# The opening of the projection stage rebuilt in a hybrid attention and short-convolution block

### What does this kernel compute?

```python
D_MODEL, BATCH, SEQ = 2048, 4, 4096         # 8 query heads, 2 kv heads of 128, conv width 1024

def reference(x, norm_in, w_in, q_norm, k_norm, conv_w, conv_b, w_out, norm_final):
    tables = axial_rope_tables(S)
    split_idx = list(np.cumsum(SPLIT_SIZES)[:-1])
    h = x
    for layer in range(DEPTH):              # DEPTH = 1
        hn = rmsnorm(h, norm_in[layer])
        proj = jnp.einsum('bsd,de->bse', hn, w_in[layer])          # (B,S,6656)
        q, k, v, g_attn, cb, cc, cx, g_conv = jnp.split(proj, split_idx, axis=-1)
        attn = gqa_attention(q, k, v, q_norm[layer], k_norm[layer], tables) * jax.nn.silu(g_attn)
        conv = short_conv(cb, cc, cx, conv_w[layer], conv_b[layer]) * jax.nn.silu(g_conv)
        mixed = jnp.concatenate([attn, conv], axis=-1)             # (B,S,2048)
        h = h + jnp.einsum('bse,ed->bsd', mixed, w_out[layer])
    return rmsnorm(h, norm_final)

def rmsnorm(x, g):
    y = x * lax.rsqrt(jnp.mean(x * x, axis=-1, keepdims=True) + EPS)
    return y * g
```

### Which lines change?

The first stage's start is written out by hand as far as tile 5, and then the loop goes on from there.

- The norm row comes as one row of 8 KB instead of 128 copies (1 MB). TensorE spreads it with four matmuls of a row of ones, and ScalarE copies them into `GB`.
- The halo rows come with the features on the partitions, so tile 0 is no longer squared, scaled and transposed as the others are: one matmul with ones sums the squares, and VectorE makes `HH` directly.
- Tiles 1 to 4 are requested at once, tiles 4 and 5 into memory of `HN`'s last quarter, which is filled only by tiles 13 to 16. The K and V weights are requested once tile 3 has landed, the first convolution block right behind them, tile 5 after the second weight quarter, tiles 6, 7 and 8 after the fourth.
- K and V of tiles 1 to 4 are computed by weight quarters: for each quarter the four matmuls of each of the four tiles, into four PSUM banks. Convolution slot 0 follows, then tile 5's K and V.
- The work of ScalarE, VectorE and GpSimd is reordered to fit, and the constants are prepared later. Convolution blocks 1, 2 and 3 are requested after tile 6's norm factor and in rounds 7 and 8.

Left out of the diff: the removed case of two rows in the helpers with their counts shifted by one, the new semaphores, the constants' preparation, which is only moved into a function, and the host's rearrangement of the halo rows and the norm row.

```diff
-    x_halo = din("x_halo", [2, D])
+    x_halo = din("x_halo", [128, KC, 2])
+    gfm_d = din("gfm", [128, KC])
...
-    gin_d = din("gin", [128, D])
+    gin_d = din("gin", [1, D])
...
-    XH = flat_f32(PG[:, :, :])
+    HN3 = HN[:, 3, :, :].rearrange("p a b -> p (a b)").bitcast(F32)
+    XE = [HN3[:, 0:2048], HN3[:, 2048:4096]]
+    XH = QN[:, 0:32].rearrange("p (k c) -> p k c", k=KC)
+    GFM = QN[:, 32:48]
+    XHG = QN[:, 64:96].rearrange("p (k c) -> p k c", k=KC)
+    HSQ = QN[:, 128:160]
+    RH = QN[:, 192:194]
+    ONES = GT[:, 0, 0:128]
+    GROW = U[0:1, 0:2048]
...
     def x_buf(f):
-        return XH if f == HALO else XS[(f - 1) % 3]
+        if f in (4, 5):
+            return XE[f - 4]
+        return XS[f % 3 if f >= 6 else f - 1]
+
+    def x_prev(f):
+        return f - 5 if f <= 8 else f - 3
 
     def wait_x(eng, f):
-        if f == HALO:
-            eng.wait_ge(d_xh, 16)
+        if f in (4, 5):
+            eng.wait_ge(d_xe[f - 4], 16)
+        elif f < 4:
+            eng.wait_ge(d_x[f - 1], 16)
         else:
-            eng.wait_ge(d_x[(f - 1) % 3], 16 * ((f - 1) // 3 + 1))
-
-    def rows(f):
-        return 2 if f == HALO else 128
+            eng.wait_ge(d_x[f % 3], 16 * (f // 3))
...
             def load_x(f):
-                src, n = x_src(f)
-                if f >= 4:
-                    sp.wait_ge(v_hn, f - 2)
-                done = d_xh if f == HALO else d_x[(f - 1) % 3]
-                sp.dma_start(out=x_buf(f)[0:n, :], in_=src).then_inc(done, 16)
+                if f >= 6:
+                    sp.wait_ge(v_hn, x_prev(f))
+                if f in (4, 5):
+                    done = d_xe[f - 4]
+                else:
+                    done = d_x[f % 3 if f >= 6 else f - 1]
+                sp.dma_start(out=x_buf(f), in_=x_src(f)).then_inc(done, 16)
...
-            load_x(0)
-            load_x(1)
-            sp.dma_start(out=GB, in_=gin_d).then_inc(d_gb, 16)
-            load_x(2)
-            load_x(3)
+            sp.dma_start(out=GROW, in_=gin_d).then_inc(d_gb, 16)
+            sp.dma_start(out=XH, in_=x_halo).then_inc(d_xh, 16)
+            sp.dma_start(out=GFM, in_=gfm_d).then_inc(d_xh, 16)
+            for f in range(1, 5):
+                load_x(f)
...
             for dst, src in ((GQ[:, :], gq_d), (GK, gk_d), (CONVW, convw_d), (CONVB, convb_d)):
                 sp.dma_start(out=dst, in_=src).then_inc(d_const, 16)
-            for f in range(4, NFR):
+            load_tabk(0)
+            sp.wait_ge(d_wkv[1], 16)
+            load_x(5)
+            sp.wait_ge(d_wkv[3], 16)
+            for f in range(6, NFR):
                 load_x(f)
-                if f == 4:
-                    load_tabk(0)
                 if f == 6:
                     load_tabk(1)
...
+            def kv_quarter(f, c):
+                t = f - 1
+                if c == 0:
+                    pe.wait_ge(a_ht, f)
+                    pe.wait_ge(v_ht, f)
+                for kc in range(4 * c, 4 * c + 4):
+                    ins = pe.matmul(out=PS[:, t, :], lhsT=HN[:, 0, kc, t * 128:(t + 1) * 128],
+                                    rhs=WKV[:, kc, :], start=(kc == 0), stop=(kc == KC - 1))
+                if c == 3:
+                    ins.then_inc(s_kv, 1)
...
+            pe.wait_ge(p_one, 1)
+            pe.wait_ge(d_gb, 16)
+            for j in range(4):
+                pe.matmul(out=PS[:, j, :], lhsT=ONES[0:1, :], rhs=GROW[:, j * 512:(j + 1) * 512],
+                          start=True, stop=True).then_inc(s_gb, 1)
+            pe.wait_ge(v_hsq, 1)
+            pe.matmul(out=PS[:, 6, 0:32], lhsT=ONES, rhs=HSQ, start=True, stop=True).then_inc(s_hs, 1)
             pe.wait_ge(d_id, 16)
-            front_transposes(0)
-            for f in range(NFR):
+            for f in range(1, 4):
+                front_transposes(f)
+            pe.wait_ge(a_gb, 4)
+            for c in range(4):
+                pe.wait_ge(d_wkv[c], 16)
+                for f in range(1, 5):
+                    if c == 0 and f == 4:
+                        front_transposes(4)
+                    if c == 3 and f == 3:
+                        front_transposes(5)
+                    kv_quarter(f, c)
+            conv_project(0, range(KC))
+            for f in range(5, NFR):
+                if f == 5:
+                    kv_project(f)
                 if f + 1 < NFR:
                     if f - 1 in S1_HALO:
                         pe.wait_ge(v_halo, S1_HALO[f - 1] + 1)
                     front_transposes(f + 1)
-                if f > 0:
+                if f > 5:
                     kv_project(f)
                 if f in S1_HALO:
-                    pe.wait_ge(a_ht, f + 2)
+                    pe.wait_ge(v_hh, 1)
+                    pe.wait_ge(a_ht, f + 1)
+                    pe.wait_ge(v_ht, f + 1)
                     conv_halo(4 * S1_HALO[f] + CC, 4, 0)
                     conv_halo(4 * S1_HALO[f] + CX, 4, 2)
                 for n in s1_slots(f):
...
+            front_square(1)
+            for j in range(4):
+                act.wait_ge(s_gb, j + 1)
+                act.copy(out=GB[:, j * 512:(j + 1) * 512], in_=PS[:, j, :]).then_inc(a_gb, 1)
+            front_square(2)
+            front_square(3)
+            front_copy(1)
+            front_square(4)
+            front_copy(2)
+            front_copy(3)
+            front_copy(4)
+            front_square(5)
+            v_copy(0)
+            k_squares(0)
+            front_copy(5)
+            front_square(6)
+            for f in range(5, NFR):
...
-            front_ms(0)
+            dve.wait_ge(d_xh, 32)
+            dve.tensor_tensor(out=HSQ, in0=QN[:, 0:32], in1=QN[:, 0:32], op=ALU.mult).then_inc(v_hsq, 1)
             front_ms(1)
-            front_scale(0)
             front_scale(1)
-            front_copy(0)
-            for f in range(NFR):
-                if f + 2 < NFR:
+            front_ms(2)
+            front_scale(2)
+            front_ms(3)
+            front_copy(1)
+            front_scale(3)
+            front_ms(4)
+            front_copy(2)
+            front_scale(4)
+            dve.wait_ge(s_hs, 1)
+            ch(dve.tensor_reduce(out=RH, in_=PS[:, 6, 0:32].rearrange("p (k c) -> p c k", k=KC), axis=AX.X,
+                                 op=ALU.add))
+            ch_wait()
+            dve.tensor_scalar(out=RH, in0=RH, scalar1=1.0 / D, scalar2=EPS, op0=ALU.mult,
+                              op1=ALU.add).then_inc(v_hms, 1)
+            front_copy(3)
+            front_copy(4)
+            ch(dve.tensor_tensor(out=XHG, in0=XH, in1=GFM.unsqueeze(2).to_broadcast([128, KC, 2]), op=ALU.mult))
+            ch_wait()
+            dve.wait_ge(p_hpow, 1)
+            dve.tensor_tensor(out=HH[:, :, :], in0=XHG, in1=RH.unsqueeze(1).to_broadcast([128, KC, 2]),
+                              op=ALU.mult).then_inc(v_hh, 1)
+            constants()
+            front_ms(5)
+            front_scale(5)
+            qk_ms(0)
+            front_copy(5)
+            k_post(0)
+            front_ms(6)
+            front_scale(6)
+            for f in range(5, NFR):
...
+            pool.memset(ONES, 1.0).then_inc(p_one, 1)
             pool.dma_start(out=IDENT[:, :], in_=ident_d).then_inc(d_id, 16)
+            pool.memset(V1[:, :, :, 128:130], 2.0)
+            pool.memset(MHALF, -0.5).then_inc(p_init, 1)
+            pool.wait_ge(p_init, 1)
+            front_pow(1)
+            wait_x(pool, 3)
             for c in range(4):
                 pool.dma_start(out=WKV[:, 4 * c:4 * c + 4, :].rearrange("p k c -> p (k c)"),
                                in_=wkv_d[c]).then_inc(d_wkv[c], 16)
-            pool.memset(V1[:, :, :, 128:130], 2.0)
-            pool.memset(MHALF, -0.5).then_inc(p_init, 1)
-            pool.wait_ge(p_init, 1)
-            for f in range(2):
+            load_conv(0)
+            for f in range(2, 5):
                 front_pow(f)
-            for f in range(NFR):
+            pool.wait_ge(v_hms, 1)
+            pool.tensor_tensor(out=RH, in0=RH, in1=MHALF[:, 0:2], op=ALU.pow).then_inc(p_hpow, 1)
+            front_pow(5)
+            qk_pow(0)
+            front_pow(6)
+            load_conv(1)
+            for f in range(5, NFR):
                 if f + 2 < NFR:
                     front_pow(f + 2)
                 if f >= 3 and f % 2 == 1:
                     qk_pow((f - 3) // 2)
-                if f == 2:
-                    load_conv(0)
-                    load_conv(1)
-                if f == 5:
+                if f == 7:
                     load_conv(2)
-                if f == 6:
+                if f == 8:
                     load_conv(3)
```

More of the change, by code:

```diff
@@ L241, in build_program @@
         d_x = [sem("d_x%d" % i) for i in range(3)]
+        d_xe = [sem("d_xe0"), sem("d_xe1")]
         d_xh = sem("d_xh")
@@ L258, in build_program @@
         d_ot = sem("d_o_tr")
+        s_gb = sem("pe_gain_rows")
+        s_hs = sem("pe_halo_sum")
         s_tr = sem("pe_front_tr")
@@ L269, in build_program @@
```

(101 more changed lines are left out.)

13 lines of the change are left out of this document (2 added, 11 removed).

### What does the profiler show before the change?

One profiled execution on the slowest core, in us unless ns is written; L12 is line 12 of the kernel. 1 busy time (PEld: TensorE's weight loads), 2 busy tenths in 40 slices (PEclk: granted clock), 3 DMA queues, 4 the chain that ended last, 5 costly groups with the idle time before them and its releaser, 6 DMA issues.

```text
span 1536.5 us, 31886 instructions; the slowest of 8 cores (1532.6 to 1536.5 us)
## 1 busy us (share of the span) xinstructions
PE 1494.8 (97%) x12048; PEld 886.2 (58%) x12048; DVE 574.1 (37%) x1153; ACT 808.1 (53%) x1154; POOL 114.8 (7%) x172
## 2 busy tenths in 40 slices
PE   3899999999999999999999999999999999999997
PEld 2455555566666666666666666666666665444443
DVE  2777658413321243223321243123421232333334
ACT  3645343266666656666666566666666567111111
POOL 1111011100000000000000000000000011000000
PEclk9999999999999999999999999999999999999999
DMA  9854664202211311302311531130231147434342
GB/s 234 199 183 128 165 175 119 58 15 50 45 29 32 56 39 28 57 18 39 54 31 29 87 59 35 29 56 19 47 56 22 32 83 145 154 152 164 144 157 110
DMA packets 71544, 128.09 MB, mean 83 GB/s; under 512 B 47458, under 2 KB 49762, under 8 KB 63074
## 3 DMA queue, kind: packets, MB, share of 16 engines
q1 hardware_dynamic: 61460, 90.36, 20.1%
q0 software_dynamic: 9936, 35.69, 14.0%
HBM read 134.45 MB, written 16.78 MB: 98 GB/s over the span
## 4 chain that ended last, share of the span: by engine, by line
PE 94%; DMA 3%; DVE 1%; issue 1%; ACT 0%; POOL 0%; DVEq 0%; SPq 0%; POOLq 0%; ACTq 0%
PE PS L491 28%; PE PS L527 15%; PE PS L632 14%; PE PS L512 14%; PE PS L464 7%; PE PS L480 7%; PE PS L457 6%; PE PS L437 2%; DMA MIX<-x_own 1%; DMA QT<-QB 1%; DMA MIX<-gin 1%; DVE MIX L804 1%; PE PS L499 0%; DVE WR L1047 0%; DVE QN L824 0%
## 5 line engine op out<-in xcount | busy, mean ns | idle before, releaser
L748 ACT ACTIVATE PG<-PS,SMALL 128x1024 bf16<-128x1024 f32 x512 | 571.0, 1116 | 355.8 <-PE PS L512 350.0
L491 PE MATMUL PS<-HN,WR 128*128 128x512 bf16 x1792 | 444.0, 379 | 0.0
L527 PEld LDWEIGHTS PS<-V,PG 128*128 128x128 bf16 x4096 | 270.8, 98 | 100.4 <-issue 2.8
L527 PE MATMUL PS<-V,PG 128*128 128x129 bf16 x4096 | 316.6, 220 | 0.4
L491 PEld LDWEIGHTS PS<-HN,WR 128*128 128x128 bf16 x1792 | 174.2, 98 | 207.7
L632 PE MATMUL PS<-HN,MIX 128*128 128x512 bf16 x768 | 176.2, 379 | 0.0
L512 PE MATMUL PS<-QT,KT 128*128 128x512 bf16 x512 | 152.1, 379 | 1.0 <-DMA QT<-QB 1.0
L512 PE MATMUL PS<-OGQ,KT 128*128 128x512 bf16 x512 | 152.3, 379 | 0.0
L464 PEld LDWEIGHTS PS<-WQA,HN 128*128 128x128 bf16 x2048 | 122.3, 98 | 22.4
L480 PE MATMUL PS<-HN,WQA 128*128 128x512 bf16 x512 | 131.1, 379 | 0.0
L464 PE MATMUL PS<-WQA,HN 128*128 128x128 bf16 x2048 | 129.9, 219 | 0.0
(11 more groups left out here) (105 smaller groups left out, 1190.1 us busy)
## 6 DMA issues: line engine op xcount, KB each, us to landing
WR<-wcv POOLq DMA_DIRECT2D x28, 512.0 KB, 6.8
MIX<-x_own SPq DMA_DIRECT2D x11, 1024.0 KB, 9.4
MIX<-x_oth SPq DMA_DIRECT2D x11, 1024.0 KB, 7.6
WQA<-x_own SPq DMA_DIRECT2D x10, 1024.0 KB, 7.0
TAB<-tabq SPq DMA_DIRECT2D x32, 256.0 KB, 3.0
HN<-wout POOLq DMA_DIRECT2D x12, 512.0 KB, 13.6
WR<-x_own SPq DMA_DIRECT2D x6, 1024.0 KB, 4.8
WQA<-x_oth SPq DMA_DIRECT2D x5, 1024.0 KB, 8.5
```

The source lines that it names most:

```text
L491: ins = pe.matmul(out=PS[:, conv_bank(n), :], lhsT=WC[w_home(wi)][:, kc, :], rhs=HN[:, b, kc, :], start=(kc == 0), stop=(kc == KC - 1))
L527: ins = pe.matmul(out=PS[:, 4 + qt // 2, (qt % 2) * 256:(qt % 2) * 256 + 129], lhsT=PT[e % 3][:, i, qt * 128:(qt + 1) * 128], rhs=V1[:, h ...
L748: act.activation(out=PT[e % 3], in_=PS[:, 2 * (e % 2):2 * (e % 2) + 2, :], func=AF.Exp, bias=NEGB, scale=1.0).then_inc(a_ex, 1)
```

### How long did it take before?

| | before |
|---|---|
| median time | 1539.02 us |
| lowest and highest of 3 | 1538.37 and 1834.8 us |
| profiled execution | 1538.01 us, span of the slowest core 1536.5 us |
| spans of the 8 cores | 1532.6 to 1536.5 us |
| granted TensorE clock of the cores | 0.996 to 0.999 |
| TensorE matmul busy | 1494.8 us (97%) |
| ScalarE, VectorE, GpSimd busy | 808.1 us (53%), 574.1 us (37%), 114.8 us (7%) |
| DMA moved | 128.09 MB, mean 83 GB/s |

### Faster or slower?

Run time stayed within half a per cent, up by 0.15%.

The changed kernel takes 1541.05 us (median of 20 runs) against 1538.95 us before (20 runs). The ratio is 1.0015, 95% interval 1.0009 to 1.0022: about 2.3 us slower, where 10.5 us faster had been forecast. Runs in which one die was held at a lower clock, up to 1835 us in either kernel, are left out of the ratios. The profiled execution took 1541.81 us, with a span of 1540.3 us on its slowest core, core 6 (before: core 5, 1536.5 us).

The account below looks back on a forecast made before the run. TensorE's idle time in the opening, about 34 us and held by full DMA engines, was the ceiling. Tiles 6 and 7 ending near 66 us for 74.8, plus about 2 us idle, won 9 to 11: 1539.0 - 10.5 = 1528.5 us, within 1521 to 1537.

Parts of the forecast that it names:

- TensorE follows the landing of the weight quarters: Opening, K and V of tiles 1 to 4: each quarter gives TensorE 3.6 us of work, so it keeps up with landings.
- from slot 1 on nothing waits: Opening after block 1 lands near 53 us: slot 1 ends near 57, tiles 6 and 7 with transposes near 66.
- What bounds the kernel: Whole kernel: TensorE is busy nearly all the time after the opening, so only its idle time there, about 34 us, can be won.
- The transfers: Opening: full DMA engines hold it; reads of 1 MB take 3.8 us each, the last weight quarter landing at 36 to 37.
- The quarters follow the weights and end near 40: K and V of tiles 1 to 4: TensorE keeps up with the landing weight quarters, 3.6 us each, ending near 40 us.
- ends near 47: Convolution slot 0: its block shares with tile 6 and lands at 42 to 44 us, so the slot ends near 47.
- ends near 57: Convolution slot 1: block 1, requested after tile 6's norm factor near 46 us, lands near 53; the slot ends near 57.
- near 66: Tiles 6 and 7 with their transposes end near 66 us; before, tile 7's K and V ended at 74.8.
- As TensorE never catches up later, they stay: After the opening: the 9 to 11 us won there remain to the end, giving 1528.5 us.
- The other side the forecast named: Opening: late weight quarters and block 1 keep TensorE idle as before, quarters at 5.5 for 3.6 us; 1542 us, no separate chance.

### Why was the prediction wrong?

In this part a quarter is the 16 matmuls that one quarter of the K and V weights gives for tiles 1 to 4, a slot is 16 matmuls of the convolution's projections over four tiles, and blocks 0 and 1 are the weights of slots 0 and 1.

The prediction had the change 10.5 us faster; it was 2.3 us slower (ratio 1.0015, 1.0009 to 1.0022). The main cause: the new order serves tiles 1 to 4 early and leaves tiles 5 to 8 and convolution block 1 late, so TensorE's lead is used up again before slot 2. The start of the scaling of tiles 2, 3 and 4 moved from 25.0, 30.3 and 39.7 us to 20.6, 23.9 and 27.2, but that of tile 5 stayed at 44.8 (45.0 before), and those of tiles 6, 7 and 8 moved from 51.2, 59.0 and 67.6 to 54.1, 65.4 and 71.1.

Two steps of the forecast failed. The first: TensorE follows the landing of the weight quarters. It followed the preparation of the tiles instead, so on the slowest core slot 0 ended at 55.4 us for the forecast 47, a lead of 2.0 us over the kernel before where 10.4 had been forecast. The second: from slot 1 on nothing waits. TensorE waited for tile 7 and ran at the lower clock, so tiles 6 and 7 ended at 78.8 us for 66. Of these 12.8 us, 8.4 were missing at the end of slot 0, 0.2 more by the end of slot 1, and 4.2 more behind it.

With tile 5 requested behind tile 4 and tile 7 squared ahead of tile 6's copies, without moving anything else, the ratio came back from 1.0015 to 1.0000 (0.9988 to 1.0012, which still touches the interval of the changed kernel); with block 1 requested behind block 0 and tile 2's norm factor worked out between the weight requests as well, it was 0.9986 (0.9977 to 0.9996).

Point by point:

- **What bounds the kernel: right.** Only idle time in the opening could be won. From slot 2 to the end both kernels take 1455 to 1456 us, so a microsecond at slot 2 on the latest core is a microsecond in the result.
- **The transfers: right in size, the weights 1.5 to 2.5 us too early.** The forecast was 3.8 us for each read of 1 MB, the fourth weight quarter landing at 36 to 37 us and block 0 at 42 to 44. They landed at 38.5 (18.8 + 19.7) and 42.7 (19.4 + 23.3) on the slowest core.
- **"The quarters follow the weights and end near 40": wrong.** All but their last eight matmuls were through at 42.9 to 45.2 us, and the last eight, behind tile 5's transposes, at 47.5 to 51.9. The first quarter had landed at 25.8 us (17.2 + 8.6) and TensorE began it at 29.1. What it waited for was the preparation of tiles 1, 2 and 3, one after the other, 3.3 us each on VectorE: the first tile was scaled at 15.6 us, no earlier than before (15.7) although the 1 MB of norm rows was gone, since the tile now landed at 10.3 us beside three others and ScalarE then loaded its table (1.28 us), squared it and copied out the norm row (2.03 us). Tile 2's factor then stood behind five DMA requests in GpSimd's program. So the first projection starts when it did before (28.0 to 29.4 us for 28.7 to 29.4). After it comes a fixed amount of TensorE work. With the factor moved up the quarters started at 26.7 to 27.7 us for 28.2 to 30.0 without that move. Then two of the eight cores waited 0.4 and 0.7 us for the first weight quarter, and 44 of the quarters' matmuls still ran in 9.66 us without a gap: the landing of weights held the start a little once the tiles came sooner, and nothing behind it. Requesting the weights at the start made the kernel 8.8 us slower than before, and tile 4 was scaled 8 us later than in the changed kernel.
- **Slot 0 "ends near 47": it ended at 50.9 to 55.4 us.** A step was missing. Tile 5's transposes stand in the middle of the fourth quarter, and tile 5, requested after the second quarter (29.5 us), landed at 41.5 us on the slowest core and was scaled by 47.1. TensorE idled 3.1 us and then ran at a granted clock of 0.61 (48 to 52 us). With tile 5 requested behind tile 4, slot 0 started at 45.5 to 48.1 us for 47.3 to 51.8, and the quarters were not disturbed. By the ratios (1.0015 and 1.0005, whose intervals overlap) only about 1.5 us of that reached the end: slot 1 waited for block 1 and took 4.8 to 5.9 us on all cores, for 3.4 to 3.6 on six of eight.
- **Slot 1 "ends near 57", tiles 6 and 7 "near 66": they ended at 65.6 and 78.8 us on the slowest core.** The forecast saw that block 1 is requested behind tile 6's norm factor, but put that at 46 us from the landing of tile 6. The factor also stands behind the norm and rotary steps of the first K pair on VectorE; the request went out at 53.9 and block 1 landed at 60.6. Tile 5's wait hid it on all cores but one (0.6 us): with that wait gone, TensorE waited up to 2.1 us for block 1. Requested behind block 0, block 1 let slot 1 start by 59.3 us on the latest core for 60.7.
- **Tile 7, not in the sum at all.** Before, squares ran three tiles ahead; in the new order tile 7's stand behind tile 6's copies and the squares of the second K pair. It had landed at 49.5 us (requested at 39.7) and was scaled at 65.4, and TensorE idled 2.9 us for it. With its squares moved ahead that wait went on every core, but the time fell by only about 1.2 us, less than the intervals of the two ratios can tell apart. On the slowest core of that kernel slot 1 took 5.26 and tile 8's K and V 5.30 us for 3.62, at the lower clock; a core without these slow stretches needed 29.0 us from the start of slot 0 to that of slot 2, for 32.9 on the same core of the changed kernel.
- **"As TensorE never catches up later, they stay": wrong as used.** A lead of TensorE stays only if its inputs keep the same lead. The lead at the end of tile 5's K and V was 61.7 - 58.8 = 2.9 us, and at slot 2 it was 81.2 - 84.7 = -3.5. The 6.4 us between are, in the order of the timeline: tile 6's transposes, which before stood ahead of tile 5's K and V (0.9), the wait for their copies ahead of the halo matmuls (1.5), the wait for tile 7 (2.9), its transposes and tile 6's K and V at the lower clock (1.87 for 1.06 and 4.36 for 3.62: 1.6), less 0.5 us by which the wait ahead of tile 9 was shorter.
- **The other side the forecast named**, late weights and block 1, with TensorE idle as long as before and the quarters at the lower clock (1542 us), comes within 1 us of the measured time, but by luck: block 1 was late, the weights were not what TensorE waited for, and 44 of the quarters' matmuls ran at full speed.

What stays open: how much of the lower clock would go with the last short waits; what the norm row and the halo rows are worth each, which were not tried alone; and the time of block 1's earlier request alone, for which two runs at 1538.15 and 1537.03 us, against 1537.89 before, are too few. The four moves together, the fastest kernel tried, gain 2.1 us over the kernel before and not 10.5. There TensorE still idles 0.7 and 1.5 us around tile 6's transposes and 2.1 us ahead of tile 9's, and on the slowest core slot 1 and tile 8's K and V take 5.3 us each for 3.6. The wait for tile 9 (1.4 to 2.2 us in every kernel, 2.0 on the slowest core before) was attacked by no run.

### What carries over to other kernels?

When an opening is reordered, tabulate for every tile when its input is ready, before and after, and follow the table until the old schedule is met again: the tile just behind the ones served first decides whether the lead is kept. Requests issued from an engine's program wait for everything ahead of them there, so a load that needs nothing should not stand behind a computed factor. A lead on the bottleneck engine counts only if the loads, the squares and the scaling behind it are moved by the same amount.

### What did the runs show of the hardware?

- Short gaps cost twice. After 5 us in which TensorE had little work (1.59 us) the granted clock was 0.50 of full speed for the next 5 us, which is 1.2 GHz, and 16 matmuls of 512 columns took 6.43 us for 3.62. Taking one gap away often brought the slow stretch somewhere else. On the 46 cores of the changed kernel's and its variants' profiles that waited 0.8 us or less for tile 5, slot 1 took 4.7 to 6.5 us; on the five that waited 2.8 us or more, and ran slowly right after that, it took 3.4 to 3.6. The Trainium skill, page "TensorE: Matmul & The Clock Gate", section "Part 1: The HAM clock gate", says that only the two states 1.2 and 2.4 GHz occur; these traces agree, with 0.50 and 1.00 in the windows that lie within one state.
- Spreading an 8 KB row over the partitions by float32 matmuls was not short: 7.16 us on TensorE (idle then anyway) and 2.03 us of copies on ScalarE, which stood between the squares of tile 1 and those of tile 2.
- Four tiles requested at once didn't give the first one sooner: tile 1 landed at 10.3 us after its request at 2.35, for 8.5 before after 1.48, when the weights and the norm rows were on their way beside it.
